# Channel order, transposes, register loads and index work in the expert blocks of an encoder layer

**Profiler page.** One profiled execution on the slowest core, in us unless ns is written; L12 is line 12 of the kernel. 1 busy time (PEld: TensorE's weight loads), 2 busy tenths in 40 slices (PEclk: granted clock), 3 DMA queues, 4 the chain that ended last, 5 costly groups with the idle time before them and its releaser, 6 DMA issues.

```text
span 962.0 us, 34400 instructions
## 1 busy us (share of the span) xinstructions
PE 860.9 (89%) x14582; PEld 678.1 (70%) x14583; DVE 428.6 (45%) x971; ACT 226.0 (23%) x553; POOL 195.9 (20%) x394
## 2 busy tenths in 40 slices
PE   6999899999999986888888898898989989898885
PEld 5998887777778875666666677676767766676652
DVE  5699999965645375222222222222222222222227
ACT  4332214578761230010101110110111101111113
POOL 3200110000000011323223232233233322322211
PEclk9999999999999998999999999999999999999999
DMA  6444642312715899597996987959969699689988
GB/s 178 101 122 129 213 165 72 99 29 71 218 46 232 332 354 354 217 400 303 417 417 253 378 343 281 408 229 376 382 262 356 268 376 394 259 355 397 420 345 344
DMA packets 80896, 262.12 MB, mean 272 GB/s; under 512 B 18973, under 2 KB 44877, under 8 KB 56266
## 3 DMA queue, kind: packets, MB, share of 16 engines
q1 hardware_dynamic: 63392, 240.92, 65.1%
q0 software_dynamic: 7632, 18.79, 5.1%
q10 hardware_dynamic: 9818, 1.66, 0.9%
HBM read 244.39 MB, written 22.23 MB: 277 GB/s over the span
## 4 chain that ended last, share of the span: by engine, by line
PE 72%; DVE 14%; issue 7%; DMA 3%; ACT 2%; SPq 1%; POOL 0%; POOLq 0%; DVEq 0%; ACTq 0%
PE ps L1509 24%; PE ps L1555 13%; DVE big L1989 8%; PE ps L1365 7%; PE ps L1444 7%; PE ps L1229 6%; PE ps L1521 5%; PE ps L1281 1%; PE ps L1248 1%; DVE big L2322 1%; DMA big<-results 1%; ACT big L1848 1%; PE ps L1260 1%; DVE w_split L1923 1%; DMA big<-h_rows,idx_of 1%
## 5 line engine op out<-in xcount | busy, mean ns | idle before, releaser
L1509 PE MATMUL ps<-ring,big 128*32 128x128 f32 x4160 | 139.7, 278 | 31.5 <-issue 30.3
L1509 PEld LDWEIGHTS ps<-ring,big 128*32 128x32 f32 x4160 | 121.9, 112 | 52.1 <-issue 49.9
L1229 PE MATMUL ps<-hT,w_split 128*128 128x256 f32 (+1 forms) x744 | 136.6, 340 | 0.4 <-DVE big L1955 0.4
L1509 PE MATMUL ps<-big 128*32 128x128 f32 x3584 | 114.6, 273 | 17.6 <-issue 16.8
L2322 DVE TENSOR_TENSOR big<-ps,big 64x128 f32<-64x128 f32 x124 | 36.3, 293 | 205.5 <-ACT big L1848 191.6
L1229 PEld LDWEIGHTS ps<-hT,w_split 128*128 128x128 f32 x744 | 113.0, 189 | 21.0 <-issue 7.6
L1509 PEld LDWEIGHTS ps<-big 128*32 128x32 f32 x3584 | 102.0, 110 | 32.9 <-issue 29.8
L1848 ACT ACTIVATE big<-ps 64x128 f32<-64x128 f32 x124 | 33.3, 269 | 378.3 <-PE ps L1509 378.3
L2335 DVE SCALAR_TENSOR_TENSOR big<-ps,scales_of,once 128x256 f32<-128x256 f32 x61 | 29.5, 483 | 126.9 <-PE ps L1555 126.9
L1087 POOL DMA_INDIRECT big<-h_rows,idx_of x62 | 65.1, 1050 | 87.1 <-POOL idx_of L1080 48.5
L1521 PEld LDWEIGHTS ps<-ident,big 64*64 64x64 f32 x992 | 41.8, 136 | 55.1 <-issue 55.1
(11 more groups left out here) (297 smaller groups left out, 1034.6 us busy)
## 6 DMA issues: line engine op xcount, KB each, us to landing
ring<-in_w_down SPq DMA_DIRECT2D x44, 1024.0 KB, 9.9
ring<-in_w_up SPq DMA_DIRECT2D x43, 1024.0 KB, 13.1
ring<-in_w_gate SPq DMA_DIRECT2D x42, 1024.0 KB, 5.2
big<-in_w_gate SPq DMA_DIRECT2D x20, 1024.0 KB
big<-in_w_up SPq DMA_DIRECT2D x20, 1024.0 KB
big<-in_w_down SPq DMA_DIRECT2D x20, 1024.0 KB, 12.0
w_raw<-in_w_in SPq DMA_DIRECT2D x20, 512.0 KB, 4.1
results<-spare POOLq DMA_DIRECT2D x12, 512.0 KB, 3.6
```

What stands on the lines that cost most here:

```text
L1229: mm = pe.matmul(ps[:, n % 2, 0:size], w_split[:, sub, hi_w, k, :], hT[:, k // 4, hi_h, k % 4, cols], **flags)
L1509: mm = pe.matmul(ps[at:at + BLK, 6 * h, 0:P], xT[:, k, q, :], w[:, k, cols:cols + P], **flags)
```

**Old kernel.**

- median of 3 runs: 967.47 us (961.73 to 969.61)
- the profiled execution's own time: 963.92 us
- its span: 962.0 us
- TensorE, matmul / weight load: 860.9 us (89%) / 678.1 us (70%)
- VectorE / ScalarE / GpSimd: 428.6 us (45%) / 226.0 us (23%) / 195.9 us (20%)
- share of TensorE in the chain that ended last: 72%
- of that, line 1444 (rows turned) / line 1521 (hidden turned): 7% / 5%
- moved from and to memory: 262.12 MB, mean 272 GB/s

**Reference program.**

```python
g_sel = argmax(hf @ w_group + b_group)                 # one group of 4
top_v, top_j = top_k(e_logits of that group, 2)        # two of its 8 experts
gates = p_g[:, None] * softmax(top_v)
# tokens sorted by expert, in blocks; for each block x_b of expert e (D = 1024, F = 512):
hid = silu(x_b @ w_gate[e]) * (x_b @ w_up[e])
y_b = hid @ w_down[e]
x = x + sum of the token's two y, weighted by gates
y = rms_norm(x, final_g)
```

**Modification.**

- The channels of the rows are stored in another order (`h2` is written as channel `8 g + c` to place `128 c + g`), so that each quarter-row of 256 holds two whole chunks of 128, and turning a block's rows is two whole 128x128 transposes in place of eight products.
- Gate and up weights are loaded with eight rows of the matrix to a partition in place of four and four. Their columns go into the products at every second element, the down weights at every eighth, where they were contiguous.
- A hidden half is turned by one transpose of 64x128 in place of four products. Half 0 is copied out of PSUM by VectorE, half 1 by ScalarE.
- TensorE counts its block in a register, and loads the next expert's count in each block between down chunks 1 and 2, in place of two loads ahead of each expert's loop.
- Index work: VectorE works out gates and places ahead of scaling block 0's rows, TensorE sums one-hot products over the four groups of partitions with a product of its own in place of repeating each product four times, and the rows' numbers are summed within block 0.
- The last normalization writes the channels back in their natural order, into another place.

```diff
-        xT = next_of_block(KD * BLK).rearrange("p (k s n) -> p k s n", k=KD // 2, s=2)
+        xT = next_of_block(KD * BLK).rearrange("p (a s n) -> p a s n", a=2, s=QS)
+        def by_chunk(a, natural=True):
+            if natural:
+                return a.rearrange("p (g c) -> p c g", c=KD)
+            return a.rearrange("p (c g) -> p c g", c=KD)
...
             def weights_of(e, w, ks):
-                return w[0, bass.ds(e, 1), ks.start * P:ks.stop * P, :].rearrange("e (p k) d -> p (e k) d", p=P)
+                if w is w_down:
+                    return w[0, bass.ds(e, 1), ks.start * P:ks.stop * P, :].rearrange("e (p k) d -> p (e k) d", p=P)
+                return w[0, bass.ds(e, 1)].rearrange("e (p k) d -> p (e k) d", p=P)[:, ks, :]
...
             def turn_rows(rows=xb):
-                for k in range(KD // 2):
-                    for e in range(2):
-                        mm = pe.matmul(ps[64 * e:64 * e + 64, 4, 2 * BLK * k:2 * BLK * (k + 1)], rows[:, k:QD:KD // 2],
-                                       ident[:].rearrange("p (q e n) -> p e q n", q=2, e=2)[:, e], start=True, stop=True)
+                for a in range(2):
+                    mm = pe.transpose(ps[:, 4, a * P:(a + 1) * P], rows[:, a * P:(a + 1) * P], ident[:])
                 mm.then_inc(xt_ps, 1)
...
-            pe.wait_ge(xb_in[0], 16)
-            turn_rows(xb2[0])
             pe.wait_ge(order_ready, 5)
             pe.matmul(ps[:, 2, E:2 * E], column[:, 2:3].to_broadcast([E, P]), ident[0:E, 0:E], start=True, stop=True).then_inc(order_ps, 1)
             pe.matmul(ps[:, 3, E:2 * E], token[0:E, 0:1].to_broadcast([E, P]), at_place, start=True, stop=True).then_inc(order_ps, 1)
+            pe.wait_ge(xb_in[0], 16)
+            turn_rows(xb2[0])
+            def in_group(a):
+                return slice(a % QS * BLK, (a % QS + 1) * BLK)
+            def sums_of_rows():
...
-                    for s in range(QS):
-                        mm = pe.matmul(ps[s * BLK:(s + 1) * BLK, 3, 0:NB], row_hot[:, a, :], block_hot[:, a, :],
-                                       start=(a == 0), stop=(a == 2 * NT - 1))
+                    mm = pe.matmul(ps[in_group(a), 3, 0:NB], row_hot[:, a, :], block_hot[:, a, :],
+                                   start=(a < QS), stop=(a >= 2 * NT - QS))
                 mm.then_inc(idx_ps, 1)
+            def rows_and_gates():
+                pe.wait_ge(tokens_out, 1)
+                pe.matmul(ps[:, 3, NB:2 * NB], over_groups, sums_of_groups[:, 0:NB], start=True, stop=True).then_inc(idx_ps, 1)
...
-                            at, cols = (2 * a + c) * BLK, (2 * h + c) * P
-                            mm = pe.matmul(ps[at:at + BLK, 6 * h, 0:P], xT[:, k, q, :], w[:, k, cols:cols + P], **flags)
+                            at, cols = (2 * a + c) * BLK, slice(h * FH + c, (h + 1) * FH, 2)
+                            mm = pe.matmul(ps[at:at + BLK, 6 * h, 0:P], xT[:, k % 2, 2 * q + k // 2, :], w[:, k, cols], **flags)
...
-                for k in range(KF // 2):
-                    for c in range(2):
-                        mm = pe.matmul(ps[64 * c:64 * c + 64, 5 * (1 - h), k * BLK:(k + 1) * BLK],
-                                       hb[:, h * P + k:(h + 1) * P:2], ident[0:2 * BLK, c * BLK:(c + 1) * BLK], start=True, stop=True)
-                mm.then_inc(ht_ps[h], 1)
+                pe.transpose(ps[:, 5 * (1 - h), 0:2 * BLK], hb[:, h * P:(h + 1) * P], ident[0:2 * BLK, 0:2 * BLK]).then_inc(ht_ps[h], 1)
...
                 for k in range(KF):
+                    if k == KF // 2:
+                        if first:
+                            pe.wait_ge(table_ready, 2)
+                        pe.reg_mov(count, pe.value_load(table[0:1, bass.ds(following, 1)], min_val=1, max_val=MAXN))
...
-                        mm = pe.matmul(ps[c * BLK:(c + 1) * BLK, 2, 0:QD], hbT[:, k, :], down_w[s][:, k, c * QD:(c + 1) * QD],
+                        mm = pe.matmul(ps[c * BLK:(c + 1) * BLK, 2, 0:QD], hbT[:, k, :], by_chunk(down_w[s][:, k, :])[:, 2 * c:2 * c + 2],
                                        start=(k == 0), stop=(k == KF - 1))
...
-            def blocks(n, first, s, target, halves):
-                with pe.Fori(0, n) as j:
-                    expert_block(first + j, s, target, halves)
+            def blocks(s, target, halves, following):
+                pe.reg_mov(number, count)
+                with pe.Fori(0, pe.snap(number, min_val=1, max_val=MAXN)):
+                    expert_block(s, target, halves, following)
...
-                act.wait_ge(ht_ps[0], b + 1)
-                nc.scalar.activation(hbT[:, 0:KF // 2, :].rearrange("p k n -> p (k n)"), ps[:, 5, 0:KF // 2 * BLK],
-                                     ACT.Copy).then_inc(ht_ready[0], 1)
...
-                nc.vector.tensor_scalar(h2[:, t, :], x[:, t, :], r2[:, t:t + 1], None, ALU.mult).then_inc(h2_ready, 1)
+                nc.vector.tensor_scalar(by_chunk(h2[:, t, :], False), by_chunk(x[:, t, :]), r2[:, t:t + 1], None, ALU.mult).then_inc(h2_ready, 1)
...
+            def turned(b):
+                dve.wait_ge(ht_ps[0], b + 1)
+                nc.vector.tensor_copy(hbT[:, 0:KF // 2, :].rearrange("p k n -> p (k n)"), ps[:, 5, 0:KF // 2 * BLK]).then_inc(ht_ready[0], 1)
+
             def hidden(b):
-                for h in range(2):
-                    hidden_half(b, h)
+                hidden_half(b, 0)
+                turned(b)
+                hidden_half(b, 1)
...
-                nc.vector.scalar_tensor_tensor(taken_at[t][:, 0, :], taken_at[t][:, 0, :], rf[:, t:t + 1], fin_g,
-                                               ALU.mult, ALU.mult).then_inc(fin_done, 1)
+                nc.vector.scalar_tensor_tensor(by_chunk(taken_at[t][:, 1, :]), by_chunk(taken_at[t][:, 0, :], False), rf[:, t:t + 1],
+                                               by_chunk(fin_g), ALU.mult, ALU.mult).then_inc(fin_done, 1)
```

More of the change, by code:

```diff
@@ L576, in encoder @@
         base = once[:, 0:QD]
-        n2_T = sb("n2_T", [P, 2, KD // 2])
+        n2_T = sb("n2_T", [P, KD])
         ident = sb("ident", [P, P])
@@ L637, in encoder @@
         gates_block = next_of_block(2 * NT * NB).rearrange("p (a n) -> p a n", n=NB)
+        over_groups, sums_of_groups = tri[:], hots[:, D - 3 * NB:]
         FIRST_ROW, NEXT_ROW = (1, 8), (2, 0)
@@ L807, in _ @@
             sp.dma_start(br[:], bass.AP(router_b.tensor, 0, [[0, P], [1, NR]])).then_inc(small_in, 16)
-            sp.dma_start(n2_T[:], bass.AP(norm2.tensor, 0, [[KD // 2, P], [D // 2, 2], [1, KD // 2]])).then_inc(small_in, 16)
+            sp.dma_start(n2_T[:], bass.AP(norm2.tensor, 0, [[KD, P], [1, KD]])).then_inc(small_in, 16)
             def load_raw(h):
@@ L978, in _ @@
                 sp.wait_ge(fin_done, t + 1)
-                sp.dma_start(rows_of(y_prompt, y_sample, t), taken_at[t][:, 0, :]).then_inc(out_done, 16)
+                sp.dma_start(rows_of(y_prompt, y_sample, t), taken_at[t][:, 1, :]).then_inc(out_done, 16)
             sp.wait_ge(out_done, 16 * NT)
@@ L1121, in _ @@
             load_rows(3, 1)
-            pool.wait_ge(tokens_out, 1)
+            pool.wait_ge(tokens_out, 3)
             for q in range(2):
@@ L1151, in _ @@
             scales_column(2 * pairs + rest + 4, 1)
-            pool.wait_ge(tokens_out, 2)
+            pool.wait_ge(tokens_out, 4)
             pool.wait_ge(xb_in[0], 16 * (pairs + rest) + 48)
@@ L1477, in _ @@
             pe.matmul(ps[:, 3, E:2 * E], token[0:E, 0:1].to_broadcast([E, P]), at_place, start=True, stop=True).then_inc(order_ps, 1)
-            def rows_and_gates():
+            pe.wait_ge(xb_in[0], 16)
[3 more added lines that the diff above has]
+            def sums_of_rows():
                 for a in range(2 * NT):
@@ L1483, in rows_and_gates @@
                         pe.wait_ge(onehot_ready, a // NT + 5)
-                    for s in range(QS):
-                        mm = pe.matmul(ps[s * BLK:(s + 1) * BLK, 3, 0:NB], row_hot[:, a, :], block_hot[:, a, :],
-                                       start=(a == 0), stop=(a == 2 * NT - 1))
+                    mm = pe.matmul(ps[in_group(a), 3, 0:NB], row_hot[:, a, :], block_hot[:, a, :],
+                                   start=(a < QS), stop=(a >= 2 * NT - QS))
                 mm.then_inc(idx_ps, 1)
+            def rows_and_gates():
+                pe.wait_ge(tokens_out, 1)
+                pe.matmul(ps[:, 3, NB:2 * NB], over_groups, sums_of_groups[:, 0:NB], start=True, stop=True).then_inc(idx_ps, 1)
                 pe.wait_ge(onehot_ready, 7)
                 for a in range(2 * NT):
-                    for s in range(QS):
-                        pe.matmul(ps[s * BLK:(s + 1) * BLK, 5, 0:NB], row_hot[:, a, :], gates_block[:, a, :],
-                                  start=(a == 0), stop=(a == 2 * NT - 1))
+                    pe.matmul(ps[in_group(a), 5, 0:NB], row_hot[:, a, :], gates_block[:, a, :],
+                              start=(a < QS), stop=(a >= 2 * NT - QS))
                 pe.wait_ge(onehot_ready, 8)
```

(86 more changed lines are left out.)

**Effect.** Run time went up by 0.93%.

| | before | after |
|---|---|---|
| median of 21 runs | 964.67 us | 973.81 us (972.03 to 975.72) |
| span of the profiled execution | 962.0 us | 973.7 us |
| TensorE, matmul / weight load | 860.9 / 678.1 us | 913.3 us (94%) / 621.8 us (64%) |
| share of the down products in the chain that ended last | 13% | 25% |

The ratio is 1.0093, 95% interval 1.0076 to 1.0111: the kernel became slower by 0.9%. It has 30,676 instructions in place of 34,400, and TensorE is nevertheless busier.

A forecast was written before the change was run, and what follows sets the result against it. TensorE was taken to bound most expert blocks: 1.4 us saved in each of 62, 85 us, less 30 us of weight waits, plus some 5 us at the start, leaves 60 us; less 10 us for the stride, 917 us, range 885 to 985 us.

The forecast's parts named there:

- the price of the stride: Down products reading weights at every eighth element: half a time more on 2 us a block, 60 us, only 10 us subtracted.
- the mean of small effects: The 10 us subtracted for strided down weights, part of the 60 us being hidden where the weight fetch no longer binds.
- The rival: Strided down products take twice their time, 2 us more a block against 1.4 us saved, near 1000 us; slower by over 1%: 0.21.
- The saved turns: Each expert block: turning rows falls from 1.20 to 0.3 us, each hidden half from 0.36 to 0.1 us; saves 1.3 us.
- The 0.2 us given back for the copy of half 0: Each block: shorter turns leave less time to cover copying half 0 out of PSUM, costing 0.2 us.
- The pause: Between blocks, 1.03 us holding the register loads and the loop's branch; 0.3 us of it taken as saved per block.
- waits for weights: Expert blocks: DMA queues have about 15% to spare on average, 1% late, so 30 us of the saving comes back.
- the index work: Around block 0, together with the rows' first turn: some 5 us saved.

**Why the prediction was wrong.**

The forecast was 917 us, 885 to 985 us, faster by over 1% with a chance of 0.72. The time lay within the range, but the kernel became slower by 0.9%, not faster, in the band that had been given 0.07.

**The main cause: the down products read their weights at every eighth element, 32 bytes apart, and take twice as long.** A group of 24 of them (matmul instructions, two to an f32 product) takes 2.88 us in place of 1.43 us, and a block's 32 take 3.93 us in place of 2.00 us: 1.93 us more for each of 62 blocks, 120 us of TensorE's time. With these weights read contiguously and everything else of the change kept (the results' columns then stand in another order, the work is the same), the kernel took 889.16 us, ratio 0.925 (0.920 to 0.930) to the kernel before. At every second element it took 891.11 us and at every fourth 969.0 us (one run each), at every eighth 973.81 us, with single products at 396, 628 and 637 ns against 386 ns contiguous. The cost thus sets in between a step of 8 and one of 16 bytes. The Trainium skill, "SBUF — State Buffer", section "Door 1: The DMA port swizzle", says that the memory works in lines of 16 bytes and that full bandwidth needs at least two accesses to a line; these four numbers agree. The same section of the Trainium skill also gives four f32 elements as how far one can stride for free; here a step of four costs 628 against 386 ns, so the measurement decides.

**The step that failed was the price of the stride.** The forecast had seen the hint (a weight load of 64 columns took 213 ns at every fourth element and 134 ns at every second), and put a doubling of the down products among the rivals, near 1000 us. But in the sum it reckoned with half a time more on the 2 us of a block's down products, 60 us, and took only 10 us of it, "as the mean of small effects", since part was to be hidden where the fetch of weights no longer binds. Measured was the whole time again, 1.93 us a block. The kernel before has TensorE busy for 91 us of 100 in these blocks, so most of a slower product had to reach the time. The term alone, with everything else of the change in place, was worth 973.81 - 889.16 = about 85 us. The rival named the mechanism that came; the time was 974 and not near 1000 us mainly because 38 us of pauses went where the forecast took 19 us.

**The saved turns came out right because two errors cancelled.** The forecast took 1.3 us a block (its own terms, 1.20 to 0.3 us for the rows and 0.36 to 0.1 us for each half, add up to 1.4 us). Turning the rows went from 1.10 to 1.20 us to 0.41 us, and the hidden halves from 0.43 and 0.36 us to 0.24 and 0.21 us: about 1.1 us less together. The 0.2 us given back for the copy of half 0 did not come: in the chain the down products follow the turned rows without a wait. So 1.1 us net was forecast and 1.1 us came.

**The pause was read wrongly, and its size came out near by luck.** The forecast spoke of 1.03 us between blocks, took 0.3 us of it in every block (19 us in all), and took 9.2 us as a block's period. The timeline of the kernel before shows the pause only at the start of an expert:

```profile
589.40 1.82 PE L1509 MATMUL ps<-ring,big 128*32 128x128 f32 x57 [1.42 <-issue]
...
598.12 3.33 PE L1509 MATMUL ps<-ring,big 128*32 128x128 f32 x113
...
607.44 2.17 PE L1509 MATMUL ps<-ring,big 128*32 128x128 f32 x72 [1.03 <-issue]
```

The gate products that begin at 589.40 and 607.44 us open an expert, those at 598.12 us the same expert's next block, which follows at once. In the whole stage, 30 of 60 blocks open with such a pause. So the mean block took 9.00 us, and the register loads ahead of each loop were the pause: with contiguous down weights, putting the loads back ahead of the loops brought pauses of 1.0 to 1.4 us and 16.9 us of time (889.16 to 906.05 us). The pauses alone were worth more than that (36.5 us of waits of the gate products with the loads put back), but the moved load has a price too: between the chunks it made a row of 24 down products take 1.60 to 1.64 us in place of 1.43 us, some 0.2 us in every block, once the products were fast.

**Why 120 us of TensorE's time made only 9 us, and 85 us when taken alone.** Between the first and the last of the 61 results of blocks that one line of the program writes lie 60 blocks. Cut by the starts of TensorE's instructions in each trace, they took, in us:

| part of the 60 blocks | before | after | after, down weights contiguous | before, with the down stride alone |
|---|---|---|---|---|
| gate and up products, with the waits in and behind them | 273.3 | 271.5 | 282.3 | 266.6 |
| hidden halves turned | 46.7 | 28.4 | 28.2 | 45.1 |
| rows turned | 68.4 | 22.9 | 23.4 | 67.1 |
| first 8 down products | 34.6 | 62.3 | 34.5 | 62.2 |
| other 24, with the pause behind them | 117.0 | 164.9 | 91.4 | 166.2 |
| together | 540.0 | 550.0 | 459.8 | 607.2 |

In the kernel before, the other 24 take 1.32 us where no pause follows, in the kernel after 2.75 us (from their first start to the next gate product's, and so a little less than the 1.43 and 2.88 us above, which run to the end of the last). So the stride cost 27.7 us in the first 8 and 60 x 1.43 = 86 us in the others, about 114 us in these 60 blocks. Against it stand 64 us from the turns, 38 us of pauses that are gone (117.0 - 60 x 1.32), and 2 us from the gate and up products: 10 us are left, as measured. The gate and up products themselves take 4.34 us where a block shows them without a break, against 4.17 us before; they are read at every second element now, which was not tried alone.

The pauses would have gone either way. On the kernel before, the stride alone cost 68 us and not 120 us: of the 38 us of pauses about 1 us was left, which fits a sequencer that works ahead while slow products run. The register loads' saving and the slow products hide the same pause, so it counts once. And with the stride taken out, the blocks took 90 us less, but the DMA queues are at 0.97 to 1.00 of the time (393 to 410 GB/s from 450 to 650 us), the gate and up products took 11 us more with their waits, and the stretch behind the last of these results grew from 38.8 to 44.3 us, with 5.3 us of waits for weights in it. So not all of TensorE's saving reaches the end. Without its 10 us for the stride, the forecast was 60 us saved, with 30 us coming back as waits for weights. That was too small: 73 us were saved (962.62 to 889.16 us), and 9.5 us of waits were put to the weights.

**A second stride, at the end.** The last normalization writes and reads one operand at every eighth element. VectorE takes 2109 ns in place of 1281 ns for each of six, and the stretch behind the last blocks is 2.6 us longer; with this operation alone made contiguous it was 36.0 us again (36.2 us before). That is about a quarter of the measured loss, and the forecast had no term for it. The operation that writes the rows in their new order became slower too (median 1184 ns against 749 ns, six times), but the first block's result came no later for it (384.9 against 385.8 us).

**What stays open.** Why the gate and up products with their waits took 7 us less when the stride alone was put on the kernel before. Whether one stream of products slows as four at once do, and what a step of 12 bytes costs: neither was tried. How much the index work gave by itself was not tried; the forecast had some 5 us for it and the rows' first turn, and all of the start together gave 0.9 us up to the first block's result in the kernel after and 3.1 us in the run with the normalization made contiguous, whose program is the same up to there.

**What to carry to other kernels.**

Before operands are reordered to make a small operation whole, price the stride that this puts on the large ones: a step over 8 bytes on f32 operands doubled the down products here, and one strided load in the trace before had already hinted at it (213 against 134 ns). Where a hint in the trace names such a cost on the bounding engine, carry it in the sum in full, not as a mean. Count a saving once: the moved register loads and the slow products hid the same pause. And look at where a pause recurs (each block or each expert) before it is multiplied.

**What the runs showed of the hardware.**

Four TensorE products in different column groups, each with its own stream of f32 operands, slow down together by a factor of 2.0 at a step of 32 bytes (120 against 60 ns a product in a row of 24, 2.88 against 1.43 us). At 16 bytes one product shows 628 ns, nearly the 637 ns of 32 bytes; at 8 bytes it shows 396 ns, 2.6% over the 386 ns of contiguous reads. VectorE is not exempt: an f32 operation on 1024 elements took 2109 against 1281 ns with the output and one input at a step of 32 bytes, and another 1184 against 749 ns with its input so. TensorE's sequencer can load registers and turn the loop while products are queued: a pause of 1.0 to 1.4 us was gone both when the load stood ahead of the last 16 products and when the last 24 took 2.88 us in place of 1.43 us. The load is not free: between products that took 1.43 us in a row without it, the row took 1.60 to 1.64 us; in the row of 2.88 us it did not show.
